# A hybrid decoder layer on eight cores: transposes moved from TensorE to DMA, and waits dropped between groups of a down projection

## The chip, the cores and the metric

The kernel runs on the 8 cores of one Trainium2 chip. Every core computes 4 of the 32 sequences, 8192 positions, with its own copy of all weights; nothing passes between cores. The metric is the device time in microseconds of the slowest core.

## The reference

One decoder layer, for x of 32 x 2048 x 1024 in float32:

```python
proj = einsum('bsd,dc->bsc', x, w_in)                    # 1024 -> 1536 columns
xp, zg = proj[..., :512], gelu(proj[..., 512:])          # pooling group | gating group (u, v)
pool_out = per-group linear map of (trailing means over 2/4/8/16 positions - xp), scaled
sgu_out  = u * (tril(W_s) @ LN(v) + b_s)                 # in chunks of 128 positions, 4 heads
mix = concat([pool_out, sgu_out]) @ w_out                # 1024 -> 1024
h = LN(alpha * x + mix)
y = LN(alpha * h + (silu(h @ w_gate) * (h @ w_up)) @ w_down)   # d_ff = 2816
```

## The kernel before

Each core works through 16 tiles (NMT) of 512 positions, each tile being four blocks of 128. Matmuls take bf16 operands and add up in PSUM, which has eight banks of 128x512 f32. A helper class, Sched (lines 27 to 122), takes the work in program order, appends each step to the list of its engine, and puts in front of it the semaphore waits that its declared reads and writes need. Its rule on an engine's own earlier work matters here: `_need` (line 41) drops a wait on the same engine's earlier step if the new step only writes what that one wrote or read, but keeps it if the new step *reads* what that one wrote. A name given as `excl` counts as read and as written (line 82).

The function ffn(mt) holds the main loop. For tile mt it runs 22 slots of the gate and up projections (it_gu: per slot 8 matmuls at line 574 and 8 at line 577, both with hT as the moving operand), and then 12 slots of the down projection: two halves of 512 output columns, each half in six groups of DN_GROUPS = 4, 4, 4, 4, 4, 2 rows of weights. A group is one step on TensorE (f_dn, line 663), with 16 matmuls (8 in the last group of a half) at line 667. All six groups of a half add into the same four PSUM banks, which are held for that half (bank_hold, line 658). VectorE then adds them to the residual (line 679).

Work for the *next* tile is spread over these slots by plan(mt): in the gate and up slots its input projections (it_v, it_p, it_s, it_u), its output projection (it_o, line 512) and first norm (it_on: VectorE applies the norm, ScalarE writes the bf16 block hbr at line 535); in the down slots 1, 2, 3 and 8 the transposes of its four normed blocks (it_t). One it_t is 8 transposes of 128x128 by TensorE against an identity (line 549) into a PSUM bank, and a ScalarE copy of 128x1024 from there into hT (line 555). The next tile's first gate and up slot needs all four blocks of hT. In each slot run_slot() first issues the TensorE parts of the slot, and after them the parts that follow (`post`), so that the queues of the engines keep this order.

Weights for the 22 + 12 slots come through a ring of seven buffers of 512 KB (lines 261 to 295), issued six slots ahead (issue_to); a buffer is loaded again when TensorE has finished the slot that read it. In tile 0 and half of tile 1 they come as f32 through GpSimd's queue, which casts them, and SyncE writes the bf16 form to memory (keep); afterwards SyncE's queue loads that form. SyncE's queue also carries x and the output, GpSimd's the transposed input xT.

The first tile is prepared in the prologue (lines 692 to 724), with it_t(0, b) among the input projections of tile 1. In plan() it_t is called for tiles 1 to 15, and there are none in the last tile's down slots.

```python
S.task("pe", f_dn, reads=[f"ring{s}"] + [f"aT{4 * kg + kk}" for kk in range(nk)],
       excl=[bn(b_) for b_ in bd])
```

Of the kernel before, what the change touches and what calls it, by code (L numbers as in the profile page):

```python
# [26 lines left out]
class Sched:  # L27
# [60 lines left out]
        self._commit(tok, reads, writes)  # L88
        return tok

    def dma(self, q, out, in_, reads=(), writes=()):
        waits = self._deps(q, reads, writes, strict=True)
        i = self.dma_rr[q]
        self.dma_rr[q] = (i + 1) % len(self.dma_sems[q])
        sem = self.dma_sems[q][i]
        prev = self.dma_cnt[q][i]
        if prev > 0 and self.waited[q].get(id(sem), 0) < prev:
            waits.append((sem, prev))
        self._emit_waits(q, waits)
        self.dma_cnt[q][i] = prev + 16  # L100
        tok = (sem, prev + 16, None, True)

        def fn(e, out=out, in_=in_):
            return e.dma_start(out=out, in_=in_)
        self.prog[q].append(("op", fn, sem, 16))
        self._commit(tok, reads, writes)
        return tok
# [16 lines left out]
def build_nc():  # L124
# [30 lines left out]
    with ExitStack() as es:  # L155
        def sb(name, shape, dt):
            return es.enter_context(nc.sbuf_tensor("sb_" + name, list(shape), dt))
# [29 lines left out]
        hbr = sb("hbr", [128, HB, D], BF16)  # L187
        hT = sb("hT", [128, 8, 512], BF16)
# [6 lines left out]

        eng_sems = {e: es.enter_context(nc.semaphore("sem_" + e)) for e in Sched.ENGS}
        dma_sems = {q: [es.enter_context(nc.semaphore(f"dsem_{q}{i}")) for i in range(8)]
                    for q in ("sp", "pool")}
        S = Sched(eng_sems, dma_sems)

        from collections import deque
# [2 lines left out]
        def bank():  # L204
            b = free_banks.popleft()
            free_banks.append(b)
            return b

        def bank_hold():
            return free_banks.popleft()  # L210

        def bank_release(b):
            free_banks.append(b)

        def bn(b):
            return f"psb{b}"
# [4 lines left out]
        def ln_new():  # L221
            r = ln_ctr[0] % LR
            ln_ctr[0] += 1
            return r
# [53 lines left out]
        def issue_to(n):  # L278

            while issued[0] < min(n, NMT * NS):  # L280
                mt, i = divmod(issued[0], NS)
                s = issued[0] % RING
                slot_of[mt, i] = s
                dst, src, kept = ring_ap(i, s)
                if from_f32(mt, i):
                    S.dma("pool", dst, src, writes=[f"ring{s}"])
                else:
                    S.dma("sp", dst, kept, reads=[f"scr{i}"], writes=[f"ring{s}"])
                issued[0] += 1

        def keep(mt, i):
            if (mt == 0 and i % 2) or (mt == 1 and i % 2 == 0):
                s = slot_of[mt, i]
                src, _, kept = ring_ap(i, s)
                S.dma("sp", kept, src, reads=[f"ring{s}"], writes=[f"scr{i}"])
# [241 lines left out]
            return None, post, 0  # L537

        def it_t(mt, b):
            hb = (mt * 4 + b) % HB  # L540
            c = {}

            def pe():
                bk = c["bk"] = bank()
                pv = ps[:, bk, :].bitcast(BF16)

                def f(t):
                    for k in range(8):
                        ins = t.transpose(pv[:, k * 128:(k + 1) * 128], hbr[:, hb, k * 128:(k + 1) * 128], ident[:])  # L549
                    return ins  # L550
                S.task("pe", f, reads=[f"hb{hb}", "ident"], excl=[bn(bk)])

            def post():
                bk = c["bk"]
                S.task("act", lambda a: a.activation(  # L555
                    out=hT[:, :, b * 128:(b + 1) * 128],
                    in_=ps[:, bk, :].bitcast(BF16).rearrange("p (k t) -> p k t", k=8), func=AF.Copy),
                    excl=[bn(bk)], writes=[f"hT{b}"])
            return pe, post, 1


        sil_ctr = [0]
# [42 lines left out]
        def run_slot(parts):  # L605
            pending = []
            used = 0
            for pe, post, nb in parts:
                if pe is not None:
                    if used + nb > len(free_banks):  # L610
                        for p in pending:
                            p()
                        pending.clear()
                        used = 0
                    pe()
                    used += nb
                if post is not None:
                    pending.append(post)
            for p in pending:
                p()  # L620

        def plan(mt, ln2):

            fill = [[] for _ in range(NS)]
            for b, it in enumerate(ln2):
                fill[1 + 2 * b].append(it)
            m = mt + 1
            if m < NMT:
                if mt:
                    for b in range(4):  # L630
                        fill[b].append(it_v(m, b))
                        fill[b + 1].insert(0, it_vn(m, b))
                    for i, g in enumerate((3, 2, 1, 0)):
                        fill[4 + i].append(it_p(m, g))
                    for h in range(4):
                        fill[8 + h].append(it_s(m, h))
                        fill[8 + h].append(it_u(m, h))
                o0 = 13 if mt else 5
                for b in range(4):
                    fill[o0 - 4 + 2 * b].append((None, lambda gb=m * 4 + b: load_x(gb), 0))  # L640
                    fill[o0 + 2 * b].append(it_o(m, b))
                    fill[o0 + 1 + 2 * b].insert(0, it_on(m, b))
                for b, s in enumerate((1, 2, 3, 8)):
                    fill[NJ + s].append(it_t(m, b))
            return fill

        def ffn(mt, ln2):
            fill = plan(mt, ln2)
            for j in range(NJ):
                issue_to(mt * NS + j + RING - 1)  # L650
                run_slot(fill[j] + [it_gu(j, slot_of[mt, j])])
                keep(mt, j)
            bd = None
            rs = [ln_new() for _ in range(4)]
            for c, (half, kg) in enumerate(chunks):
                issue_to(mt * NS + NJ + c + RING - 1)
                if kg == 0:
                    bd = [bank_hold() for _ in range(4)]
                s = slot_of[mt, NJ + c]
                nk = DN_GROUPS[kg]  # L660

                def pe(s=s, kg=kg, bd=bd, nk=nk):
                    def f_dn(t):
                        for kk in range(nk):
                            k = 4 * kg + kk
                            for b in range(4):
                                ins = t.matmul(ps[:, bd[b], :], lhsT=aT[:, k, b * 128:(b + 1) * 128],  # L667
                                               rhs=ring[:, s, 512 * kk:512 * kk + 512], start=(k == 0), stop=(k == NJ - 1))
                        return ins
                    S.task("pe", f_dn, reads=[f"ring{s}"] + [f"aT{4 * kg + kk}" for kk in range(nk)],  # L670
                           excl=[bn(b_) for b_ in bd])

                post = None
                if kg == NG - 1:
                    def post(bd=bd, half=half):
                        for b in range(4):
                            hs = (mt * 4 + b) % H_RING
                            z = hr[:, hs, half * 512:(half + 1) * 512]
                            S.task("dve", lambda v, z=z, b_=bd[b]: v.scalar_tensor_tensor(  # L679
                                out=z, in0=z, scalar=ALPHA, in1=ps[:, b_, :], op0=ALU.mult, op1=ALU.add),  # L680
                                reads=[f"h{hs}"], excl=[bn(bd[b])], writes=[f"h{hs}"])
                            bank_release(bd[b])
                        for b in range(4):
                            hs = (mt * 4 + b) % H_RING
                            ln_stats(rs[b], half, hr[:, hs, half * 512:(half + 1) * 512], f"h{hs}")
                            if half == 1:
                                ln_fin(rs[b], 2)
                run_slot(fill[NJ + c] + [(pe, post, 0)])
                keep(mt, NJ + c)
            return [it_ln2(mt, b, rs[b]) for b in range(4)]  # L690
# [115 lines left out]
```

How the kernel before makes its waits and increments, by code:

```python
    def run(self, eng, handle):  # L117
        for item in self.prog[eng]:
            if item[0] == "wait":
                handle.wait_ge(item[1], item[2])
            else:
                item[1](handle).then_inc(item[2], item[3])
```

## Time and profile before

| | |
|---|---|
| median of 3 runs | 2539.39 us (2538.42 to 2539.64) |
| the profiled execution | 2536.16 us; span of its slowest core, core 0: 2534.6 us |
| spans of the eight cores | 2531.2 to 2534.6 us |
| busy share of the span | TensorE 96%, VectorE 59%, ScalarE 18%, GpSimd 6% |
| matmuls, 128x512 unless noted | 5632 gate and up, 2816 down, 1024 output, 512 each for the three input projections; 512 transposes of 128x128 |

All durations below are from the profiled execution, core 0 unless another is named. The record of a matmul lasts until its result is out (379 ns for 512 columns), while the next one starts earlier; what a matmul costs in a stream is therefore the distance from one start to the next, which is read from the order of time, not from a mean duration. A wait that has no other engine at its end is called "issue" in the profile. Times in the order-of-time views are microseconds from the span's start.

### The profile page before, as it was taken

The page shows a single profiled execution, that of the slowest core. Times are in us where ns is not written, and L with a number is a line of the kernel's source. Part 1 is how long each engine was busy: PE and PEld are TensorE (multiplying, and loading weights), DVE is VectorE, ACT ScalarE, POOL GpSimd, SP SyncE. Part 2 cuts the span into 40 slices and gives each one's busy share as a digit, 9 for nine tenths or more (in the row PEclk, how much of TensorE's full clock was granted, in tenths as well). Part 3 has the DMA queues.
Part 4 walks back from the last instruction along what each step waited for, and adds up shares of the span by engine and source line. Part 5 has one row for each costly group of instructions (what it writes and reads, how often), then busy time and mean ns, then how long its engine had stood idle before and what let it go on. Part 6 is the DMA issues. An engine that isn't in the chain of part 4 may idle for free.

```text
span 2534.6 us, 34452 instructions; the slowest of 8 cores (2531.2 to 2534.6 us)
## 1 busy us (share of the span) xinstructions
PE 2442.0 (96%) x11578; PEld 1120.2 (44%) x11812; DVE 1496.0 (59%) x2378; ACT 455.3 (18%) x721; POOL 154.4 (6%) x289
## 2 busy tenths in 40 slices
PE   5899999999999999999999999999999999999996
PEld 2344444444444444444444444444444444444442
DVE  4662755637566474765737566475764738566453
ACT  1211221112111121221112111121121212211110
POOL 2111100000000000000000000000000000000000
PEclk8899999999999999999999999999999999999998
DMA  9689885536345363443545445363454534444362
GB/s 205 134 144 200 221 201 175 179 118 183 127 134 168 129 183 125 158 146 129 175 133 158 140 135 168 125 196 119 140 160 135 181 125 155 142 138 157 117 203 79
DMA packets 106876, 389.00 MB, mean 153 GB/s; under 512 B 12240, under 2 KB 12496, under 8 KB 104400
## 3 DMA queue, kind: packets, MB, share of 16 engines
q1 hardware_dynamic: 95760, 338.24, 40.0%
q0 software_dynamic: 10944, 48.53, 12.6%
q8 instruction: 99, 1.62, 0.3%
q14 instruction: 73, 0.60, 0.1%
HBM read 384.40 MB, written 50.86 MB: 172 GB/s over the span
## 4 chain that ended last, share of the span: by engine, by line
PE 92%; DMA 3%; DVE 3%; issue 2%; ACT 0%; POOL 0%; DVEq 0%; ACTq 0%; POOLq 0%; SPq 0%
PE ps L574 24%; PE ps L577 24%; PE ps L667 23%; PE ps L512 9%; PE ps L415 4%; PE ps L485 4%; PE ps L380 4%; DMA sb_ring<-w_down 1%; PE ps L549 1%; DMA sb_aT<-wpT 1%; PE ps L463 0%; DMA scr_dn<-sb_ring 0%; DVE sb_lnst L227 0%; DVE sb_hr L242 0%; DVE sb_hr L245 0%
## 5 line engine op out<-in xcount | busy, mean ns | idle before, releaser
L574 PE MATMUL ps<-sb_hT,sb_ring 128*128 128x512 bf16 x2777 | 661.6, 379 | 6.2 <-DVE sb_t1r L470 3.1
L577 PE MATMUL ps<-sb_hT,sb_ring 128*128 128x512 bf16 x2740 | 660.1, 379 | 4.0
L667 PE MATMUL ps<-sb_ring,sb_aT 128*128 128x512 bf16 x2748 | 630.1, 379 | 20.2 <-PE ps L667 2.4
L574 PEld LDWEIGHTS ps<-sb_hT,sb_ring 128*128 128x128 bf16 x2816 | 275.5, 98 | 337.2 <-issue 5.9
L667 PEld LDWEIGHTS ps<-sb_ring,sb_aT 128*128 128x128 bf16 x2816 | 265.8, 98 | 356.9 <-issue 62.1
L577 PEld LDWEIGHTS ps<-sb_hT,sb_ring 128*128 128x128 bf16 x2816 | 275.9, 98 | 333.1 <-issue 1.6
L588 DVE SCALAR_TENSOR_TENSOR sb_silr<-sb_silr,ps 128x512 f32<-128x512 f32 x352 | 241.5, 686 | 281.1 <-ACT sb_silr L586 280.0
L679 DVE SCALAR_TENSOR_TENSOR sb_hr<-sb_hr,ps 128x512 f32<-128x512 f32 x128 | 79.4, 682 | 522.2 <-PE ps L667 522.2
L586 ACT ACTIVATE sb_silr<-ps 128x512 f32<-128x512 f32 x352 | 207.6, 594 | 871.5 <-PE ps L577 687.0
L591 DVE SCALAR_TENSOR_TENSOR sb_aT<-sb_silr,ps 128x512 bf16<-128x512 f32 x352 | 242.0, 688 | 63.9 <-DVE sb_silr L588 59.7
L512 PE MATMUL ps<-sb_wout,sb_mixT 128*128 128x512 bf16 x1001 | 231.8, 382 | 7.0 <-DVE sb_mixT L494 5.7
L237 POOL TENSOR_TENSOR sb_lnst<-sb_lnst,sb_mhalf 128x1 f32<-128x1 f32 x192 | 111.7, 582 | 1750.9 <-DVE sb_lnst L234 1740.4
L227 DVE BATCH_NORM_STATS2 sb_lnst<-sb_hr 128x6 f32<-128x512 f32 x256 | 172.1, 688 | 13.2
L512 PEld LDWEIGHTS ps<-sb_wout,sb_mixT 128*128 128x128 bf16 x1024 | 100.8, 99 | 128.9 <-issue 10.0
L535 ACT ACTIVATE sb_hbr<-sb_hr 128x1024 bf16<-128x1024 f32 x64 | 67.6, 1057 | 348.9 <-DVE sb_hr L245 348.9
L555 ACT ACTIVATE sb_hT<-ps 128x1024 bf16<-128x1024 bf16 x64 | 65.5, 1024 | 358.7 <-PE ps L549 358.7
L415 PE MATMUL ps<-sb_xT,sb_wp 128*128 128x512 bf16 x504 | 122.3, 388 | 0.6 <-issue 0.2
L485 PE MATMUL ps<-sb_xT,sb_wu 128*128 128x512 bf16 x497 | 118.7, 379 | 0.8
L380 PE MATMUL ps<-sb_wv,sb_xT 128*128 128x512 bf16 x475 | 116.1, 386 | 0.3
L521 DVE SCALAR_TENSOR_TENSOR sb_hr<-sb_hr,ps 128x512 f32<-128x512 f32 x128 | 86.6, 676 | 24.3 <-PE ps L512 24.3
L245 DVE SCALAR_TENSOR_TENSOR sb_hr<-sb_hr,sb_lnst,sb_b1B 128x1024 f32<-128x1024 f32 x64 | 82.2, 1284 | 12.9 <-DVE sb_hr L242 12.9
L245 DVE SCALAR_TENSOR_TENSOR sb_hr<-sb_hr,sb_lnst,sb_b2B 128x1024 f32<-128x1024 f32 x64 | 82.2, 1285 | 7.9 <-DVE sb_hr L242 1.6
(54 smaller groups left out, 1024.9 us busy)
## 6 DMA issues: line engine op xcount, KB each, us to landing
sb_ring<-scr_gu SPq DMA_DIRECT2D x319, 512.0 KB, 5.1
sb_ring<-scr_dn SPq DMA_DIRECT2D x144, 512.0 KB, 3.2
sb_hr<-x SPq DMA_DIRECT2D x64, 512.0 KB, 7.8
out<-sb_hr SPq DMA_DIRECT2D x64, 512.0 KB, 3.1
sb_ring<-w_gate_up POOLq DMA_DIRECT2D x33, 512.0 KB, 10.4
sb_xT<-xT POOLq DMA_DIRECT2D x15, 1024.0 KB, 11.6
scr_gu<-sb_ring SPq DMA_DIRECT2D x22, 512.0 KB, 9.0
sb_ring<-w_down POOLq DMA_DIRECT2D x16, 512.0 KB, 16.1
```

What stands on the lines that cost most here:

```text
L227: S.task("dve", lambda v: v.bn_stats(out=lnst[:, r, 6 * c:6 * c + 6], in_=src), reads=[name], writes=[f"lnst{r}_{c}"])
L245: S.task("dve", lambda v: v.scalar_tensor_tensor(out=src, in0=src, scalar=lnst[:, r, 15:16], in1=bB_, op0=ALU.mult, op1=ALU.add), reads=[n ...
L380: ins = t.matmul(ps[:, bk, :], lhsT=xT[:, k, b * 128:(b + 1) * 128], rhs=wv[:, k, :], start=(k == 0), stop=(k == 7))
L415: ins = t.matmul(ps[:, bk, :], lhsT=wp[:, k, g * 128:(g + 1) * 128], rhs=xT[:, k, :], start=(k == 0), stop=(k == 7))
L485: ins = t.matmul(ps[:, bk, :], lhsT=wu[:, k, h * 128:(h + 1) * 128], rhs=xT[:, k, :], start=(k == 0), stop=(k == 7))
L512: ins = t.matmul(ps[:, b_, :], lhsT=mixT[:, k, b * 128:(b + 1) * 128], rhs=wout[:, k, n_ * 512:(n_ + 1) * 512], start=(k == 0), stop=(k == 7))
L574: ins = t.matmul(ps[:, bg, :], lhsT=ring[:, s, 256 * k:256 * k + 128], rhs=hT[:, k, :], start=(k == 0), stop=(k == 7))
L577: ins = t.matmul(ps[:, bu, :], lhsT=ring[:, s, 256 * k + 128:256 * k + 256], rhs=hT[:, k, :], start=(k == 0), stop=(k == 7))
L586: S.task("act", lambda a: a.activation(out=silr[:, q, :], in_=ps[:, bg, :], func=AF.Tanh, scale=0.5), excl=[bn(bg)], writes=[f"sil{q}"])
L588: S.task("dve", lambda v: v.scalar_tensor_tensor(out=silr[:, q, :], in0=silr[:, q, :], scalar=1.0, in1=ps[:, bg, :], op0=ALU.add, op1=ALU. ...
L591: S.task("dve", lambda v: v.scalar_tensor_tensor(out=aT[:, j, :], in0=silr[:, q, :], scalar=0.5, in1=ps[:, bu, :], op0=ALU.mult, op1=ALU.m ...
L667: ins = t.matmul(ps[:, bd[b], :], lhsT=aT[:, k, b * 128:(b + 1) * 128], rhs=ring[:, s, 512 * kk:512 * kk + 512], start=(k == 0), stop=(k = ...
```

## The change

Two edits. First, it_t still transposes on TensorE for tile 0, but for tiles 1 to 15 it returns no TensorE part: its `post` is one DMA, issued from ScalarE's queue, that reads the block hbr (128 x 1024 bf16, 256 KB) and writes it transposed into hT. ScalarE's queue gets eight semaphores for it. 60 blocks go this way, four to a tile. Second, the groups of a down half declare the four banks as written only, except the first group of each half, which still declares them `excl`.

```diff
-    def dma(self, q, out, in_, reads=(), writes=()):
+    def dma(self, q, out, in_, reads=(), writes=(), transpose=False):
...
-            return e.dma_start(out=out, in_=in_)
+            return (e.dma_start_transpose if transpose else e.dma_start)(out=out, in_=in_)
...
-                    for q in ("sp", "pool")}
+                    for q in ("sp", "pool", "act")}
...
-            return pe, post, 1
+
+            def by_dma():
+                S.dma("act", hT[:, :, b * 128:(b + 1) * 128], hbr[:, hb, :], reads=[f"hb{hb}"], writes=[f"hT{b}"],
+                      transpose=True)
+            return (pe, post, 1) if mt == 0 else (None, by_dma, 0)
...
+                    banks = [bn(b_) for b_ in bd]
                     S.task("pe", f_dn, reads=[f"ring{s}"] + [f"aT{4 * kg + kk}" for kk in range(nk)],
-                           excl=[bn(b_) for b_ in bd])
+                           writes=banks if kg else (), excl=() if kg else banks)
```

## Rows read from the trace of the kernel before

**Rows 1.** Spans and mean granted TensorE clock of the cores; here the slowest.
```profile
core 0: 2534.6 us, clock 0.988
```

**Rows 2.** The chain that ended last, from the page: shares of the span by engine.
```profile
PE 92%; DMA 3%; DVE 3%; issue 2%; ACT 0%; POOL 0%; DVEq 0%; ACTq 0%; POOLq 0%; SPq 0%
```

**Rows 3.** Stretches of core 0: length, busy time of each engine, clock, DMA share, GB/s.
```profile
210.00:250.00 40.00, 38.17 (x197) 17.73 (x199) 6.24 (x10) 4.69 (x5) 4.24 (x8) 1.00 1.03 200
...
1019.00:1130.27 111.27, 110.74 (x519) 50.93 (x528) 85.16 (x134) 22.74 (x40) 7.18 (x13) 1.00 0.48 151
1130.27:1168.00 37.73, 36.77 (x190) 17.01 (x192) 7.52 (x12) 5.75 (x7) 0.00 (x0) 1.00 0.41 139
```

**Rows 4.** What TensorE waited for, core 0: us in total, times, longest.
```profile
PE ps L667 <- PE ps L667: 2.4, 7, 0.4
PE ps L574 <- DVE sb_hr L679: 1.0, 1, 1.0
PE ps L667 <- DMA sb_ring<-w_down: 0.8, 1, 0.8
```

**Rows 5.** TensorE in order of time, down slots 1 and 2 of one tile.
```profile
1133.56 0.61 PE L549 MATMUL ps<-sb_ident,sb_hbr 128*128 128x128 bf16 x8
1134.01 3.62 PE L667 MATMUL ps<-sb_ring,sb_aT 128*128 128x512 bf16 x16
1137.46 0.61 PE L549 MATMUL ps<-sb_ident,sb_hbr 128*128 128x128 bf16 x8
```

**Rows 6.** The same view, last tile: 48 gate and up matmuls lie between these.
```profile
2461.59 1.89 PE L574 MATMUL ps<-sb_hT,sb_ring 128*128 128x512 bf16 x8
...
2471.95 3.62 PE L667 MATMUL ps<-sb_ring,sb_aT 128*128 128x512 bf16 x16
```

**Rows 7.** The transposes' group on the page: busy us, mean ns of one, idle before.
```profile
L549 PE MATMUL ps<-sb_ident,sb_hbr 128*128 128x128 bf16 x512 | 39.8, 222 | 6.5 <-ACT sb_hbr L535 3.5 <-DVE sb_lnst L227 3.0
```

**Rows 8.** Weight loads in order of time, last tile: second and last group, 152 matmuls apart.
```profile
2475.68 3.15 PEld L667 LDWEIGHTS ps<-sb_ring,sb_aT 128*128 128x128 bf16 x16 [0.61 <-issue]
...
2511.27 1.42 PEld L667 LDWEIGHTS ps<-sb_ring,sb_aT 128*128 128x128 bf16 x8 [0.61 <-issue]
```

**Rows 9.** Waits of the down projection's weight loads, all tiles: us, times, longest.
```profile
PEld ps L667 <- issue: 62.1, 100, 1.3
```

**Rows 10.** ScalarE in order of time, around one tile's down slots.
```profile
1130.86 1.07 ACT L586 ACTIVATE sb_silr<-ps 128x512 f32<-128x512 f32 x2
...
1158.98 1.02 ACT L555 ACTIVATE sb_hT<-ps 128x1024 bf16<-128x1024 bf16 x1 [15.89 <-PE ps L549]
1173.73 0.60 ACT L387 ACTIVATE sb_gvr<-ps 128x512 f32<-128x512 f32 x1 [13.72 <-PE ps L380]
```

**Rows 11.** DMA issues: count, KB each, median us from issue to landing.
```profile
sb_ring<-scr_gu SPq DMA_DIRECT2D x319, 512.0 KB, 5.1
sb_ring<-scr_dn SPq DMA_DIRECT2D x144, 512.0 KB, 3.2
...
sb_ring<-scr_dn SPq DMA_DIRECT2D x30, 256.0 KB, 2.7
...
sb_ring<-w_down POOLq DMA_DIRECT2D x2, 256.0 KB, 18.9
```

**Rows 12.** TensorE in order of time, tile 0's down slots on core 1.
```profile
209.76 3.62 PE L667 MATMUL ps<-sb_ring,sb_aT 128*128 128x512 bf16 x16
...
251.38 1.89 PE L380 MATMUL ps<-sb_wv,sb_xT 128*128 128x512 bf16 x8
```

**Rows 13.** The same stretch on core 0.
```profile
210.08 3.62 PE L667 MATMUL ps<-sb_ring,sb_aT 128*128 128x512 bf16 x15
...
252.42 1.89 PE L380 MATMUL ps<-sb_wv,sb_xT 128*128 128x512 bf16 x8
```

**Rows 14.** What TensorE waited for on core 6, between 75 and 400 us.
```profile
PE ps L667 <- DMA sb_ring<-scr_dn: 1.1, 1, 1.1
```

**Rows 15.** DMA traffic of core 0 between 195 and 256 us.
```profile
DMA packets 3572, 12.14 MB, mean 199 GB/s; under 512 B 399, under 2 KB 399, under 8 KB 3567
```

## The prediction

> **What bounds the kernel now.** I read the cores first: core 0 is the slowest, at a mean clock of 0.988 [rows 1], and its spread to the others is small, so one core tells the story. Then the chain that ended last: 92% of it is TensorE [rows 2]. So a step that TensorE no longer makes is worth its whole length, as long as nothing else becomes late. The stretches say how much room there is. In a tile's gate and up slots TensorE is busy for 110.74 of 111.27 us, and VectorE, the next engine, for 85.16; in the down slots VectorE is busy for 7.5 of 37.7 us, and DMA for about 0.4 of its time; the granted clock is 1.00 (2.4 GHz) in both [rows 3]. Then I look at what TensorE waits for. After the prologue the only named waits are a few of line 667 on itself and two single ones in tile 0 [rows 4]. Tile 0 is a case of its own: there DMA is full, 1.03 at 200 GB/s [rows 3].
>
> **The unit.** A 128x512 matmul in a stream: 48 of them lie between 2461.59 and 2471.95 [rows 6], so 10.36/48 = 0.2158 us. The recorded 379 ns would be wrong here, since the next matmul starts before the record ends.
>
> **Removed: 60 transposed blocks on TensorE.** One block of 8 transposes holds TensorE from 1133.56 to 1134.01, or 0.45 us, and the group of 16 matmuls after it takes 1134.01 to 1137.46 = 3.45 us, which is 16 x 0.2158 with nothing over [rows 5]. So 0.45 us is the whole cost of a block. 60 x 0.447 (8 x 0.0559) = **26.8 us**. The mean record of 222 ns [rows 7] times 480 would give 107 us and would be wrong for the same reason as above. The Trainium skill (TensorE: Matmul & The Clock Gate, Part 4: PE-mode transpose) gives about 275 ns for one transpose inside a kernel; by it the 480 would be worth an estimated 132 us, and the trace disagrees, with 0.45 us for eight.
>
> **Removed: the self-waits of the down groups.** In the last tile, which has no transposes, the second group's first weight load is at 2475.68 and the last group's at 2511.27, with 152 matmuls between [rows 8]. That is 35.59 us, where 152 x 0.2158 = 32.80; the 2.79 us over are 9 boundaries between groups of one half (four in the first, five in the second half), so 0.31 us each: the group waits until the last result of the group before is out. The boundary between the halves is not among them, since it waits for other banks. A tile has 10 such boundaries. In tiles 0 to 14 four of them have a transposed block in them, and no stall stands behind one [rows 5]: the block hides the wait. So 15 x 6 + 10 = 100 boundaries stall, and the trace counts 100 [rows 9]. 100 x 0.31 = **31 us**. With the transposes gone, the other 60 boundaries would stall as well, if the second edit were not there; with it, they do not. The two edits therefore have to be priced together: per tile 4 x 0.447 + 6 x 0.31 = 3.64 us, 15 x 3.64 + 3.1 = 57.7 us. The groups still accumulate in order on one engine, and inside a group the same four banks are added to every fourth matmul without a stall (the 3.45 us above), so I see nothing that would hold them apart.
>
> **Removed: 60 copies of 1.02 us on ScalarE.** They are worth nothing. ScalarE waits between them, 15.89 us before the fourth [rows 10].
>
> **Added: four DMA transposes per tile on ScalarE's queue.** Each waits for its block of hbr and for the end of gate and up slot 21, the last reader of hT. In ScalarE's queue nothing stands between slot 21's activation and these four, and their waits do not name the down slots, so all four go out as soon as that activation ends, not at slots 1, 2, 3 and 8. In the tile shown that is 1130.86 + 1.07 = 1131.93, or 1.8 us after the down slots began (the 16 matmuls ahead of 1133.56 [rows 5], so 1130.11). Behind them on ScalarE stands the next tile's first gelu, some 42 us later [rows 10]; so even a slow issue is covered. Who waits for the transposes is the next tile's first gate and up slot: 12 down slots of 176 x 0.2158 = 38.0 us and one block of it_v (1.73 us) after the start. So the window is 39.7 - 1.8 = 37.9 us for 1 MB. No row shows a transposing DMA. The nearest rows by size are plain 256 KB loads: 2.7 us, and at worst 18.9 us in the full stretch of tile 0 [rows 11]. At 2.7 us four in series take 11 us. At 18.9 us they fit if they overlap, as those loads did, and do not fit in series (76 us). I take the short side, near 2.7 to 6 us, since DMA is at 0.41 in these slots [rows 3]: cost nothing, with 20 us or so to spare. The Trainium skill (Advanced Engine Details and Errata, X-Bar Transpose) says that transposing DMAs are about as fast as plain ones, at 350 to 400 GB/s; by it a block would take an estimated 0.7 us and the sum would stay as it is, and no run here shows it.
>
> Ring loads share the DMA engines with them. A load goes out when a buffer is free, about six groups (21 us) ahead of its use, and lands in 3.2 to 5.1 us [rows 11]; a delay of 10 us is covered. This does not hold in tile 0. There core 1 takes 41.62 us for the down slots [rows 12], which is just 38.0 + 1.79 + 1.86; core 0 takes 42.34 [rows 13], since it waited for a weight load (0.8 us, [rows 4]), and core 6 waited too [rows 14]. So on the slowest cores loads already end last there, TensorE's 3.6 us cannot be had, and 1.05 MB more have to move through a full DMA: at 199 GB/s [rows 15] up to 5.3 us. The bounds for tile 0 are a gain of 3.6 and a loss of 5.3; I take the gain as lost and half of the bytes as paid, -2.6. The Trainium skill (DMA: Bandwidth & Descriptors, Issuing engines are not separate DMA queues) says the same of ScalarE's queue, that its DMAs run on the same 16 engines; by a queue of its own the tile would gain its 3.6.
>
> **The sum.** 57.7 - 3.6 - 2.6 = 51.5 us. The profiled execution took 2536.16 us, so 2484.7 there. The median of the runs is 3.2 us above the profiled one (0.13%); with that, 2539.4 - 51.5 = **2488 us**. Prologue, last norm and last stores stay as they are.
>
> **The rivals.**
> 1. *The transposes end just late.* If one block takes about 10 us in series, four end 1.8 + 40 - 39.7 = 2.1 us late in each of 15 tiles: 31 us given back, about 2519. For it: a transpose moves 2-byte elements across partitions, and no row prices that. Against it: 1 MB in 38 us is only 28 GB/s, where the down slots move 139 [rows 3].
> 2. *The transposes set the tile, and the kernel is slower.* The place is the same, line 574 of a tile's first slot. The point is (37.9 + 3.64)/4 = 10.4 us per block in series; each us beyond costs 4 x 15 = 60 us. At the 18.9 us of [rows 11], 75.6 + 1.8 - 39.7 = 37.7 us late per tile, 565 us in all, against the gain of 57.7: about 3045. For it: one queue, four transfers issued at once, and an unknown rate. Against it: it takes four times the duration of a plain load of this size in an unloaded stretch.
> 3. *The self-waits stay in another form*, for instance if TensorE pauses anyway between groups that add to the same banks. Then all 150 boundaries of tiles 0 to 14 stall, and only 26.8 - 60 x 0.31 = 8 us come from the transposes: with the loss in tile 0 about 2535, no change. Against it: the stall-free rows inside groups.
>
> **Chances.** Forecast (2480 to 2497, its width from tile 0's bounds and the spread of runs) 0.70; rival 1 (2497 to 2528) 0.10; rival 2 0.15, with all times up to 3045; rival 3 0.03; other 0.02. The range 2480 to 2525 holds the forecast and nearly all of rival 1, about 0.80. A measurement of this kernel can tell about 0.2%, 5 us, from no change. Faster: 0.70 + 0.10 + 0.02 = 0.82; same: 0.03; slower: 0.15.
>
> **What would show it.** Right: no line 549 after the prologue; weight loads of line 667 without the 0.61 us of "issue", groups 3.45 us apart; a steady tile 3.6 us shorter; the four transposes issued within a few us of the down slots' start and landed well before line 574 of the next tile; in tile 0 a wait of line 667 on a ring load, of some us. Wrong: line 574 waits for a DMA into hT at each tile's start (rivals 1 and 2, by its length times 15), or line 667 still stalls 0.31 us per group (rival 3), or ring loads in the steady tiles make line 667 wait.

## The result, and the profile after

The changed kernel takes 2522.3 to 2530.7 us, against 2538.0 to 2539.6 of the kernel before: ratio 0.9948 [0.9932, 0.9964], or 13 us less. (The median of its seven runs, 2529.21 us, counts two in which a die ran at a lower clock; the ratio leaves them out.) It is faster, as forecast, but by 0.5%, a quarter of the forecast 51.5 us. The profiled execution took 2522.34 us, 13.8 us less than the one before, and is read below. The cores of the changed kernel, span and mean granted clock, two of them here:

```profile
core 0: 2500.2 us, clock 0.987
...
core 7: 2520.7 us, clock 0.984
```

Before, the cores lay within 3.4 us of each other, with the slowest at 2534.6 [rows 1]. Now they are 21 us apart (core 3 takes 2499.3): something costs every core a different amount. Line numbers have moved by 5: the gate and up matmuls are at 579 and 582, the down matmuls at 672. The page's chain that ended last, shares by engine:

```profile
PE 88%; DMA 5%; DVE 3%; ACTq 2%; issue 1%; ACT 0%; SPq 0%; POOL 0%; DVEq 0%; POOLq 0%
```

TensorE has lost 4 points of it against [rows 2], DMA has won 2, and ScalarE's queue (ACTq) appears with 2. What TensorE waited for on core 7 after the prologue (us in total, times, longest):

```profile
PE ps L672 <- DMA sb_ring<-scr_dn: 22.2, 2, 14.1
...
PE ps L579 <- DVE sb_lnst L234: 14.6, 1, 14.6
```

These are few and long, where [rows 4] had a few of 1 us and less. TensorE in order of time shows where they lie, tiles 0 and 1 of core 7:

```profile
210.22 26.36 PE L672 MATMUL ps<-sb_ring,sb_aT 128*128 128x512 bf16 x120
...
251.84 1.89 PE L380 MATMUL ps<-sb_wv,sb_xT 128*128 128x512 bf16 x8
268.33 3.57 PE L579 MATMUL ps<-sb_hT,sb_ring 128*128 128x512 bf16 x8 [14.60 <-DVE sb_lnst L234]
...
379.93 17.43 PE L672 MATMUL ps<-sb_ring,sb_aT 128*128 128x512 bf16 x80
405.51 6.95 PE L672 MATMUL ps<-sb_ring,sb_aT 128*128 128x512 bf16 x24 [8.15 <-DMA sb_ring<-scr_dn]
426.52 17.05 PE L672 MATMUL ps<-sb_ring,sb_aT 128*128 128x512 bf16 x72 [14.06 <-DMA sb_ring<-scr_dn]
443.40 1.89 PE L380 MATMUL ps<-sb_wv,sb_xT 128*128 128x512 bf16 x8
```

All of the long waits lie ahead of tile 2. The profile names VectorE (sb_lnst) for the 14.6 us; core 0's view of waits names the same one otherwise:

```profile
PE ps L579 <- DMA sb_hT<-sb_hbr: 14.3, 1, 14.3
```

On core 7 it is the same. Line 579 reads hT and not sb_lnst, and the last of the four transposes, issued at 262.67, takes 5.4 us and lands at 268.1, just before the matmul starts at 268.33: the moving operand is late. In the kernel before, core 0, the same view, tile 0 ends at 252.42 [rows 13]; tile 1's down slots begin, and the matmuls after them, at

```profile
364.96 3.62 PE L667 MATMUL ps<-sb_ring,sb_aT 128*128 128x512 bf16 x16
...
406.59 1.89 PE L380 MATMUL ps<-sb_wv,sb_xT 128*128 128x512 bf16 x8
```

And core 7 of the changed kernel, the last tile's down slots:

```profile
2461.40 38.15 PE L672 MATMUL ps<-sb_ring,sb_aT 128*128 128x512 bf16 x176
```

Set against each other, slowest core against slowest core (the last tile's down slots of before start at 2471.95 [rows 6]):

| stage | before | after | gain | forecast |
|---|---|---|---|---|
| start to tile 0's down slots | 210.08 | 210.22 | -0.1 | 0 |
| tile 0, down slots | 42.34 | 41.62 | +0.7 | -2.6 in all for tile 0 |
| tile 1, gate and up slots | 112.54 | 128.09 | -15.6 | (in the line above) |
| tile 1, down slots | 41.63 | 63.47 | -21.8 | +3.6 |
| tiles 2 to 14 | 2065.36 | 2018.00 | +47.4 | 13 x 3.64 = 47.3 |
| last tile's down slots to the end | 62.65 | 59.30 | +3.3 | +3.1 |
| sum | 2534.6 | 2520.7 | 13.9 | 51.5 |

So the steady tiles gave what they should to 0.1 us. The whole miss of 37.6 us lies in the tiles 0 and 1, the ones whose weights come as f32 through GpSimd's casting queue.

What the DMA engines did there, the changed kernel on core 7, three stretches: tile 0's down slots up to the end of the wait (210 to 265), tile 1's (380 to 420), a steady tile's (1150 to 1190). Queue: packets, MB, share of 16 engines; then the stretch's packets and rate, and of an issue group the KB (none for transposes) and the median us from issue to landing. q0 is GpSimd's queue, q10 the transposes'; SyncE's, q1, has 28.3%, 12.3% and 45.0%.

```profile
q0 software_dynamic: 1804, 6.01, 69.8%
...
q10 hardware_dynamic: 2215, 0.55, 6.0%
...
sb_hT<-sb_hbr ACTq DMA_TRANSPOSE x4, 31.0
```

```profile
DMA packets 4047, 3.90 MB, mean 97 GB/s; under 512 B 3225, under 2 KB 3225, under 8 KB 4046
...
q10 hardware_dynamic: 3114, 0.78, 72.7%
q0 software_dynamic: 564, 2.05, 47.2%
...
sb_hT<-sb_hbr ACTq DMA_TRANSPOSE x4, 30.1
```

```profile
q10 hardware_dynamic: 4224, 1.05, 14.5%
...
sb_hT<-sb_hbr ACTq DMA_TRANSPOSE x4, 4.9
```

Four blocks are 4224 packets, so one block is 1056 packets of 248 bytes on average, 66 for each of the 16 engines if they are spread evenly. In the steady tile a packet takes 0.145 x 40 us x 16 / 4224 = 22 ns on average and a block lands in 4.9 us. In tile 0 a packet is as short, 0.06 x 55 x 16 / 2215 = 24 ns, and yet a block takes 31 us (the median of four, 5 to 54): its time goes by between its packets. In tile 1 the packets themselves are long, 0.727 x 40 x 16 / 3114 = 149 ns on average. By the single records of the trace half of them take 18 ns, as in a steady tile, and 252 of the 3114 take over 500 ns each and together half of the time. The shares of the three queues add up to 132%, so the times of packets overlap, and a packet's time is not all its engine's own. To move 0.78 MB this queue has packets under way for 72.7% of the engines' time, and total traffic is 97 GB/s, where in the kernel before tile 1's down slots (365 to 405, core 0) moved

```profile
DMA packets 2721, 9.41 MB, mean 235 GB/s; under 512 B 304, under 2 KB 304, under 8 KB 2718
```

What the packets of tile 0 wait for can be counted. Core 7 from 220 to 225:

```profile
q0 software_dynamic: 223, 0.60, 82.0%
...
q10 hardware_dynamic: 222, 0.06, 9.1%
```

For each packet of the casting queue one packet of the transposes goes out. In steps of 5 us from 220 to 255 the two counts differ by at most 5 on core 7 and by at most 2 on cores 0 and 3. When the casting loads pause, at about 263, the rest goes at once, 2476 of the 4224 packets between 264 and 268. From 266 to 268:

```profile
q10 hardware_dynamic: 1606, 0.40, 89.6%
```

In tile 1 there is no such one for one: from 382 to 386 there are 463 packets of q10 beside 74 of q0. These are two different pictures, and the experiments below treat them as two.

### The profile page after: what moved, and what is told of

The parts are those of the page before. It is cut to its first block, busy times and chain, and to the rows that moved or that the text cites. A ratio compares the mean times of both kernels' runs of the same rounds, so it can differ in the third digit from the quotient of the medians.

```text
span 2520.7 us, 33558 instructions; the slowest of 8 cores (2499.3 to 2520.7 us)
## 1 busy us (share of the span) xinstructions
PE 2412.8 (96%) x11332; PEld 1099.5 (44%) x11332; DVE 1496.0 (59%) x2378; ACT 394.1 (16%) x661; POOL 153.9 (6%) x289
## 4 chain that ended last, share of the span: by engine, by line
PE 88%; DMA 5%; DVE 3%; ACTq 2%; issue 1%; ACT 0%; SPq 0%; POOL 0%; DVEq 0%; POOLq 0%
PE ps L579 23%; PE ps L582 23%; PE ps L672 22%; PE ps L512 8%; PE ps L415 4%; PE ps L380 4%; PE ps L485 4%; DMA scr_gu<-sb_ring 3%; ACTq L104 2%; DMA scr_dn<-sb_ring 1%; DMA sb_wv<-wv 1%; DMA sb_ring<-scr_dn 1%; DVE sb_lnst L227 1%; PE ps L463 0%; DVE sb_hr L242 0%
## 5 line engine op out<-in xcount | busy, mean ns | idle before, releaser
L579 PE MATMUL ps<-sb_hT,sb_ring 128*128 128x512 bf16 x2816 | 668.5, 380 | 17.7 <-DVE sb_lnst L234 14.6
L672 PE MATMUL ps<-sb_ring,sb_aT 128*128 128x512 bf16 x2816 | 614.3, 380 | 25.2 <-DMA sb_ring<-scr_dn 22.2
L672 PEld LDWEIGHTS ps<-sb_ring,sb_aT 128*128 128x128 bf16 x2816 | 275.7, 98 | 361.1 <-issue 32.0
L387 ACT ACTIVATE sb_gvr<-ps 128x512 f32<-128x512 f32 x64 | 38.1, 597 | 626.6 <-PE ps L380 552.0
```

Of the source, the lines that this page charges most:

```text
L579: ins = t.matmul(ps[:, bg, :], lhsT=ring[:, s, 256 * k:256 * k + 128], rhs=hT[:, k, :], start=(k == 0), stop=(k == 7))
```

## The experiments

Edits are against the changed kernel. The comparison kernel is always the kernel before, run on the same chip.

**One edit at a time.** First the waits alone, all transposes on TensorE:

```diff
-            return (pe, post, 1) if mt == 0 else (None, by_dma, 0)
+            return pe, post, 1
```

> Second edit alone: all transposes stay on TensorE, the down groups drop their self-waits. Theory (what was gained in the steady tiles is as forecast, and the DMA transposes of tiles 0 and 1 gave most of it back): 100 stalls of 0.31 us go, 31 us, less up to 2 in tile 0, so 2508 to 2511, and no wait on a DMA beyond the ones of before. Rival (the waits were worth nothing, all of the measured gain is the transposes'): within 5 us of 2539.

Measured: 2505.8 and 2507.6 us, ratio 0.9883 [0.9859, 0.9907], so 30 us less (forecast for this edit 31; the times lie just under the expected ones). Then the transposes alone:

```diff
-                           writes=banks if kg else (), excl=() if kg else banks)
+                           excl=banks)
```

> First edit alone: transposes of tiles 1 to 15 by DMA, self-waits kept. Theory: 13 steady tiles gain 4 x 0.447 - 4 x 0.31 = 0.55 us each, 7 us, and tiles 0 and 1 lose the 40 us or so that they lose in the changed kernel (waits of 14.6 us on hT, 22.2 and 2.7 us on the ring in its slowest core): 2560 to 2575, slower than before. Rival (the loads are late only because the down slots became shorter): the kept waits give 3.1 us per tile back, few stalls, 2532 to 2545.

Measured: 2567.9 to 2575.4 us, ratio 1.0137 [1.0117, 1.0157], so 35 us *more* than the kernel before. Core 0, the slowest, waits for the same two things as in the changed kernel, 12.2 us at line 579 and, by the view of waits,

```profile
PE ps L672 <- DMA sb_ring<-scr_dn: 26.6, 1, 26.6
```

The gain of the changed kernel is thus the second edit's; the first edit loses, alone and, by some 17 us, on top of the second. Both fit the sum: without the second edit the transposes save 26.8 - 18.6 = 8 us and still pay for the tiles 0 and 1.

**Which tiles lose.** DMA transposes only from tile 3 on, and only from tile 2 on (here `it_t`'s tile is the one transposed *for*, so tile 3's blocks go out in tile 2's down slots, and `mt < 2` leaves tile 0's down slots with TensorE's transposes and gives tile 1's to DMA):

```diff
-            return (pe, post, 1) if mt == 0 else (None, by_dma, 0)
+            return (pe, post, 1) if mt < 3 else (None, by_dma, 0)
```

> Both edits, but the blocks of tiles 1 and 2, which are transposed during the down slots of tiles 0 and 1, stay on TensorE; DMA from tile 3 on. Theory: 13 x 3.64 + 3.1 + up to 2 x 1.9 = 50 to 54 us, 2485 to 2490, and no wait of TensorE on a ring load or on hT beyond the ones of before. Rival (the steady tiles lose something too that the waits do not show): 2505 or more.

> Both edits, only the blocks of tile 1, transposed during tile 0's down slots, stay on TensorE; DMA from tile 2 on, so tile 1's down slots have DMA transposes beside the last f32 loads. Theory (tile 1 has a cost of its own, DMA is slowed by transposes beside those loads): 8 to 25 us more than with DMA from tile 3 on, 2495 to 2512, and line 672 waits for ring loads around 400 us. Rival (tile 1's ring loads are late only because tile 0 came out late): within 3 us of DMA from tile 3 on.

Measured: from tile 3 on 2484.2 to 2485.6 us, ratio 0.9798 [0.9779, 0.9817], 51 us less, as much as was forecast for the whole change, though by another sum. Against the waits alone, on the same chip, it is 21.6 us less: that is what 13 tiles of transposes are worth once the waits are gone (forecast 13 x 4 x 0.447 = 23.2). From tile 2 on 2503.7 to 2513.6 us, ratio 0.9899 [0.988, 0.9919]. So tile 1's down slots cost about 24 us, and the rest of the way to the changed kernel, some 15 us, belongs to tile 0's. With DMA from tile 2 on, the waits for ring loads in tile 1 are 8.4 to 20.5 us on the eight cores; core 1 is the slowest, its wait, all of it in tile 1:

```profile
PE ps L672 <- DMA sb_ring<-scr_dn: 20.5, 2, 11.4
```

From 375 to 415 its DMA shows the picture of tile 1 again, 107 GB/s in all and the transposing queue at 64.2% of the engines' time, with nothing unusual in tile 0 ahead of it.

**What in tile 1 does it: casting loads, or stores?** Both end there (f32 loads cast by GpSimd's queue, and SyncE's stores of the bf16 form). From the version with DMA from tile 3 on, single tiles were given one or the other: casting loads for every second down weight in tiles 4 (transposes by DMA) and 6 (by TensorE), stores of every second one in tiles 9 (DMA) and 11 (TensorE), both in tile 13 (DMA).

```diff
-            return mt == 0 or (mt == 1 and i % 2 == 0)
+            return mt == 0 or (mt == 1 and i % 2 == 0) or (mt in (4, 6, 13) and i >= NJ and i % 2 == 0)
...
-            if (mt == 0 and i % 2) or (mt == 1 and i % 2 == 0):
+            if (mt == 0 and i % 2) or (mt == 1 and i % 2 == 0) or (mt in (9, 11, 13) and i >= NJ and i % 2 == 0):
...
-            return (pe, post, 1) if mt == 0 else (None, by_dma, 0)
+            return (pe, post, 1) if mt < 3 or mt in (7, 12) else (None, by_dma, 0)
```

> DMA from tile 3 on, with single suspects of tile 1 put into steady tiles' down slots: tiles 4 and 6 take every second down weight as f32 through GpSimd's casting queue (blocks transposed meanwhile by DMA in tile 4, by TensorE in tile 6), tiles 9 and 11 write every second down weight from the ring to memory again (DMA, TensorE), tile 13 has both (DMA). Theory A (transposes and casting loads slow each other): line 672 or 579 waits 5 to 25 us in tiles 4 and 13, and the transposing queue holds well over the 5.8 us of engine time of a clean tile; tiles 6, 9 and 11 clean; total 10 to 40 us above the kernel without these loads. Theory B (stores from the ring are what slows them): waits in 9 and 13, none in 4. Theory C (only the sum of both makes DMA full enough): waits in 13 alone.

Measured, one run: 2511.0 us. Core 4, the slowest, tile 4 (800 to 865), its wait and its queues:

```profile
PE ps L672 <- DMA sb_ring<-w_down: 11.0, 1, 11.0
```

```profile
q10 hardware_dynamic: 4224, 1.05, 32.3%
q0 software_dynamic: 656, 2.36, 30.5%
...
sb_hT<-sb_hbr ACTq DMA_TRANSPOSE x4, 30.4
```

Tile 9, the stores (1545 to 1620):

```profile
q10 hardware_dynamic: 4224, 1.05, 8.8%
...
sb_hT<-sb_hbr ACTq DMA_TRANSPOSE x4, 7.7
```

On the eight cores the longest wait in tile 4 is 5.6 to 12.1 us (on core 3 at line 579 for hT, on the others at line 672). In tile 6, with the same casting loads and no DMA transposes, there is none, nor in tiles 9 and 11. In tile 13 five cores wait 5.3 to 10.6 us and three do not wait. Casting loads and DMA transposes together make the stall; casting loads alone do not, and stores beside transposes do not. All loads of GpSimd's queue cast in this kernel, so whether it is the cast or the queue, no run tells.

**Or just more traffic?** Again from DMA-from-tile-3: each down weight loaded twice by plain DMA in tiles 4 (DMA transposes) and 6 (TensorE), all of them cast in tiles 9 (DMA) and 11 (TensorE), and tile 13 like all of tile 1 (DMA).

```diff
-            return mt == 0 or (mt == 1 and i % 2 == 0)
+            return mt == 0 or (mt in (1, 13) and i % 2 == 0) or (mt in (9, 11) and i >= NJ)
...
-                    S.dma("sp", dst, kept, reads=[f"scr{i}"], writes=[f"ring{s}"])
+                    for _ in range(2 if mt in (4, 6) and i >= NJ else 1):
+                        S.dma("sp", dst, kept, reads=[f"scr{i}"], writes=[f"ring{s}"])
...
-            if (mt == 0 and i % 2) or (mt == 1 and i % 2 == 0):
+            if (mt == 0 and i % 2) or (mt in (1, 13) and i % 2 == 0):
...
-            return (pe, post, 1) if mt == 0 else (None, by_dma, 0)
+            return (pe, post, 1) if mt < 3 or mt in (7, 12) else (None, by_dma, 0)
```

> DMA from tile 3 on. Tiles 4 and 6 load each down weight twice by plain DMA (blocks transposed by DMA in 4, by TensorE in 6), tiles 9 and 11 take all down weights as f32 through GpSimd's casting queue (DMA, TensorE), tile 13 does all that tile 1 does, casts and stores in every slot (DMA). Theory A (casting loads): tile 4 as clean as tile 6, tile 9 loses 15 us or more against tile 11, tile 13 loses about what tile 1 lost, 10 to 25 us. Rival (any full DMA does it): tile 4 loses as well, with its transposes taking over 10 us to land.

Measured, one run: 2533.9 us. Core 1, the slowest, in tile 4 (800 to 865, plain loads): its wait (the extra loop line moves 672 to 673) and its queues, and then the queues of tile 9 (1545 to 1620, casting loads):

```profile
PE ps L673 <- DMA sb_ring<-scr_dn: 4.1, 3, 1.8
```

```profile
q1 hardware_dynamic: 3759, 12.59, 57.0%
q10 hardware_dynamic: 4224, 1.05, 11.1%
...
sb_hT<-sb_hbr ACTq DMA_TRANSPOSE x4, 6.1
```

```profile
q0 software_dynamic: 1641, 5.41, 48.1%
q10 hardware_dynamic: 3606, 0.90, 28.2%
...
sb_hT<-sb_hbr ACTq DMA_TRANSPOSE x4, 29.6
```

Beside 12.59 MB of plain loads a transpose lands in 6.1 us, and TensorE waits 3.1 to 7.8 us in all, in pieces of at most 2.4 (0 to 1.4 in all without DMA transposes): not as clean as expected, but without a stall. Beside 5.41 MB of casting loads it takes 29.6 us; there the *first gate and up matmul* waits 7.6 to 15.6 us for hT on seven of the eight cores, as in tile 0 (15 or more was expected). The packets, though, are long, 0.282 x 75 x 16 / 3606 = 94 ns on average, as in tile 1, so the picture of tile 0 is not repeated here. With the casting loads and TensorE's transposes (tile 11) nothing waits. In tile 13, which loads as tile 1 does, the waits for scr_dn loads are 3.6 to 20.3 us. It is the kind of the loads and not their bytes. Plain loads alone did not make DMA full here, so what that would do is not tested.

**How many transposes at once.** Here the DMA-from-tile-2 version is taken, and each transpose is made to wait for the one before (a common name in `writes`), or for the last but one:

```diff
-                S.dma("act", hT[:, :, b * 128:(b + 1) * 128], hbr[:, hb, :], reads=[f"hb{hb}"], writes=[f"hT{b}"],
-                      transpose=True)
-            return (pe, post, 1) if mt == 0 else (None, by_dma, 0)
+                S.dma("act", hT[:, :, b * 128:(b + 1) * 128], hbr[:, hb, :], reads=[f"hb{hb}"],
+                      writes=[f"hT{b}", "one_transpose"], transpose=True)
+            return (pe, post, 1) if mt < 2 else (None, by_dma, 0)
```

> DMA from tile 2 on, with a tile's four transposes issued one after the other (each waits until the one before has landed). Theory A: one transpose at a time is slowed by the casting loads as much as four are, the stall in tile 1 stays within a third of the 20 us of four at once: 2500 to 2515. Rival (it is the four together that hold the engines): the ring waits in tile 1 fall under 5 us, 2486 to 2493; the steady tiles still have time for 4 x 5 us.

The second kernel differs from it only in the name, `f"transpose{b % 2}"`:

> DMA from tile 2 on, at most two transposes in flight. Theory A' with a loss that grows with the number in flight: between one at a time (2486) and four at once (2509): 2488 to 2502, ring waits of 2 to 12 us in tile 1. Rival (any second transpose in flight is as bad as four): 2505 or more.

Measured: one at a time 2485.1 and 2486.8 us, ratio 0.9804 [0.9762, 0.9846]; two at a time 2493.5 and 2508.8, ratio 0.986 [0.9788, 0.9932]. Of the two runs with two at a time the first is in the expected range and the second in the rival's, by one core alone (2507.3; the others take 2483.4 to 2496.3). The theory that a single transpose does as much harm as four had asked for a stall in the first kernel too; it falls. The waits of tile 1's down slots for scr_dn loads, over the eight cores of the profiled runs: 0 to 1.8 us with one transpose in flight, 4.4 to 10.0 with two, 8.4 to 20.5 with four. A single transpose is slow beside casting loads all the same: the first of tile 1's four, alone in flight, takes 14.2 to 18.7 us. One at a time, core 0, 365 to 415:

```profile
DMA packets 6599, 9.18 MB, mean 184 GB/s; under 512 B 4492, under 2 KB 4492, under 8 KB 6596
...
q0 software_dynamic: 472, 1.67, 29.3%
q10 hardware_dynamic: 4224, 1.05, 29.1%
...
sb_hT<-sb_hbr ACTq DMA_TRANSPOSE x4, 8.4
```

The same four blocks beside the same kind of loads now take 0.291 x 50 x 16 / 4224 = 55 ns a packet instead of 149, and total traffic is back to 184 GB/s. Part of this is that the transposes are spread over more time: from 394 on, when the casting queue has no packets left, the last two blocks go out beside plain loads alone.

**One at a time in all tiles**, tile 0's down slots included:

```diff
-                S.dma("act", hT[:, :, b * 128:(b + 1) * 128], hbr[:, hb, :], reads=[f"hb{hb}"], writes=[f"hT{b}"],
-                      transpose=True)
+                S.dma("act", hT[:, :, b * 128:(b + 1) * 128], hbr[:, hb, :], reads=[f"hb{hb}"],
+                      writes=[f"hT{b}", "one_transpose"], transpose=True)
```

> The changed kernel with one addition: a tile's four transposes go one after the other, in all tiles, tile 0's down slots included. Theory A' (it is several transposes in flight beside casting loads that hold the engines; a single one only takes its turn): tile 1 stays clean as in the run before, tile 0's four take 8 to 15 us each on a full DMA, 32 to 60 us against 38 us of down slots, so line 579 waits 0 to 20 us once: 2487 to 2508. Rival (tile 0 costs as much as with four at once): 14 us and more on hT and more on the ring, 2510 or over.

Measured: 2512.9 and 2522.3 us, above what was expected and where the rival had put it. Tile 0 is not helped: on every core the first gate and up matmul waits 19 to 20.7 us for hT. Tile 1 is not as clean as before either, with waits of 0 to 7.5 us for scr_dn loads. ScalarE's queue in order of time on core 0 (which waits 19.9 us), and the queues of core 4 from 210 to 270:

```profile
209.60 61.48 ACTq L104 DMA_TRANSPOSE sb_hT<-sb_hbr  x4
```

```profile
q0 software_dynamic: 1903, 6.36, 64.3%
...
q10 hardware_dynamic: 3168, 0.79, 7.8%
```

The packets are short (0.078 x 60 x 16 / 3168 = 24 ns) and the four blocks still need about 60 us, one after the other as well as all at once (57 us in the changed kernel, from 210.61 to 268.1). From 220 to 225 there are 255 packets of each of the two queues, one for one again. On core 0 the first two blocks take 36.7 and 20.3 us, while casting loads run; the last two, after these have paused, 3.1 and 3.8. So tile 0's cost is not that of tile 1: in both orders the blocks end only when the casting loads pause.

## Why the prediction was right and wrong

**The two savings were right.** 0.447 us for a block and 0.31 us for a stall, priced together at 3.64 us a tile, came out at 47.4 us in 13 tiles against 47.3. Among TensorE's weight loads of the changed kernel, core 7 from 460 to the end, the view of waits has one row, and none of line 672, where before it had 62.1 us [rows 9]:

```profile
PEld ps L579 <- issue: 0.2, 1, 0.2
```

So rival 3, the stalls in another form, is excluded; and that the edits hide one another's gain is shown by the runs with one of each (-30 and +35 us, together -13).

**The added transposes were right in the steady tiles.** Taken at 2.7 to 6 us each, they land in 4.9 us (median of all tiles 5.2; the 0.7 us estimated beside it in the prediction is far off), and all four are out within 8 us of the down slots' start, as the prediction had them:

```profile
1152.95 1.93 ACTq L104 DMA_TRANSPOSE sb_hT<-sb_hbr  x1
...
1154.97 4.86 ACTq L104 DMA_TRANSPOSE sb_hT<-sb_hbr  x3
```

Rivals 1 and 2, line 579 waiting for hT in each tile, did not come in tiles 2 to 15. Their mechanism came once, at the end of tile 0.

**The step that failed first: tile 0 was priced by its bytes.** The prediction saw that DMA is full there [rows 3] and charged 1.05 MB at 199 GB/s [rows 15], at most 5.3 us, half of it taken. It also said of such blocks "At 18.9 us they fit if they overlap". What the loads there set is not how long 1 MB more takes, but how often a small packet gets its turn. The measured price is 57 us for four blocks, in a window of 37.9, and the gate and up slots of tile 1 come out 15.6 us longer, where a loss of 2.6 was taken. The runs show that the packets are short, that the order, one or four at once, does not matter, and, by the counts, that one packet goes out for one of the casting queue until its loads pause. An estimate from the rows: with 1804 packets of q0 in 55 us, 4224 at one for one would take 4224 / 1804 x 55 = 129 us, so the blocks could not end in the window while such loads went on. What in tile 0 makes it one for one, and not as in tile 1, no run shows. A second part of the same step: "so even a slow issue is covered" on ScalarE. In tile 0 it was not, since the issuing engine is held as long as the transposes are:

```profile
210.61 55.43 ACTq L104 DMA_TRANSPOSE sb_hT<-sb_hbr  x4
266.14 0.60 ACT L387 ACTIVATE sb_gvr<-ps 128x512 f32<-128x512 f32 x1 [55.00 <-issue]
```

The first gelu of the next tile could not begin until 266.14, where it was counted on some 42 us after the down slots began. By the rows TensorE lost nothing more by it, since hT came no earlier. It reached further than the gelu, though: GpSimd's next casting load is issued at 268.84, behind a norm step (line 237) whose statistics on VectorE (from line 227) waited for that gelu. So the held queue seems to have had a part in the very pause in which the blocks ended. The gain of 3.6 us in tile 0's down slots was taken as lost; on the slowest core it nearly was (42.34 to 41.62), while over the eight cores these slots now take 39.1 to 44.7 us.

**The larger step that failed: tile 1 was counted as a steady tile.** It stood in the sum with +3.64 where -21.8 came out, on the words "a delay of 10 us is covered. This does not hold in tile 0". But half of its weights are f32 and cast, as the account of the kernel before says, and loads and transposes share the engines there. On six of the changed kernel's eight cores TensorE waited 8 to 22 us for ring loads: on core 7 these took 17.1 to 24.5 us to land (380 to 420, medians by kind), where the prediction had 3.2 to 5.1 and a delay of 10 us covered. The traffic of the kernel before (235 GB/s in these slots) shows no shortage; what could not be read from it is that four transposes beside casting loads bring total traffic down to about 100 GB/s. Shown: it needs casting loads (tile 4 against tile 9 of the casts and stores run, and against tile 4 of the plain loads run), it needs DMA transposes (tile 6), and it grows with the number in flight (0 to 1.8, 4.4 to 10.0, 8.4 to 20.5 us). Why several at once make some packets so long, no run shows; that stays open.

**The best version of these** transposes by DMA from tile 3 on, 2484.2 to 2485.6 us, or from tile 2 on one block at a time, 2485.1 and 2486.8. Both beat the kernel before by 50 us and the changed kernel by about 39, and that both come out near the forecast's 2488 is in part chance: the forecast had DMA transposes in tiles 0 and 1 too, at +1.0 us for the two together (3.64 - 2.6).

## What to carry to other kernels

Price a DMA that moves in small packets by its packets and by what else is in flight in that very stretch, not by its bytes: the same blocks landed in 5, 31 and 30 us (medians of four) in three stretches of one kernel. Ask of every stage that a change touches whether it is a start-up stage with loads of another kind; a change that pays in 13 tiles lost three quarters of its gain in the two others, and one condition on the tile number brings it back. Two edits that cover each other (a transpose that hides a stall) can each look good or bad alone, so their sum is made together and they are tried apart.

## What the runs showed of the hardware that was not expected

- A transposing DMA of 128x1024 bf16 is 1056 packets of 248 bytes on average; it lands in 5.2 us (median of a core's 60), in 6.1 beside doubled plain loads, and beside casting loads, four at a time, in about 30 (medians of four).
- In tile 1, with half of the loads casting, transposes do better one at a time (median 8.4 us, 184 GB/s in all) than four at once (30.1 us, 97 GB/s). In tile 0, with all of them casting, it makes no difference: there one packet of a transpose goes out for one of the casting queue. Beside plain loads that use 57% of the engines they cost 3.1 to 7.8 us of waits.
- The queue of the engine that issues a transpose is held while earlier ones are slow: 55 us of ScalarE for four in tile 0 (29.2 and 20.8 us of it by the second and the third), 38 us for three in tile 1, 1.9 us for one in a steady tile. One at a time, an issue in tile 0 takes at most 1.7 us on cores 0 and 4, and ScalarE waits for the semaphore instead.
- A stop of TensorE costs more than its length. In the changed kernel's core 7 (length, busy time of TensorE, weight loads, VectorE, ScalarE, GpSimd, granted clock, DMA share, GB/s):

```profile
255.00:270.00 15.00, 1.67 (x5) 0.59 (x6) 4.47 (x15) 0.60 (x1) 3.32 (x6) 0.62 0.93 188
...
405.00:425.00 20.00, 6.95 (x24) 2.64 (x24) 4.86 (x8) 0.00 (x0) 0.00 (x0) 0.67 1.28 109
```

  The granted clock falls to 0.62 and 0.67 on the mean of these stretches with a stop, where it is 1.00 in the steady tiles. The first eight matmuls after the 14.6 us stop take 3.57 us instead of 1.89, about the lower of the two levels, 1.2 GHz: 1.7 us on top of the wait.
